# Convolutions of one half issued back to back, v activated straight into its buffer

**Trace summary.** How to read it: one execution, slowest core, us unless ns; L and a number is a source line. 1 busy time by engine, 2 the same in 40 slices (tenths; PEclk the granted TensorE clock), 3 DMA queues, 4 the chain that set the end, 5 groups by cost and what they waited for, 6 DMA issues and landing times.

```text
span 26152.4 us, 373198 instructions; the slowest of 8 cores (25724.8 to 26152.4 us)
## 1 busy us (share of the span) xinstructions
PE 15911.0 (61%) x114070; PEld 11092.6 (42%) x114070; DVE 9108.8 (35%) x19225; ACT 10710.3 (41%) x28080; POOL 6214.5 (24%) x9602
## 2 busy tenths in 40 slices
PE   5666666666666668887455554455444554446878
PEld 4555555555555543333333333333333333333333
DVE  2222222222222221111544445444544445442222
ACT  3444444444444431111445544555555555542222
POOL 2111111111111110000433444434433334430000
PEclk7677777777777767777666566666666666667888
DMA  1000000000000020001000000000000000002000
GB/s 24 7 9 7 9 7 9 7 9 7 9 9 7 9 41 26 26 26 35 7 7 6 7 7 7 6 8 7 7 7 7 6 7 7 7 7 51 26 33 25
DMA packets 125381, 353.85 MB, mean 14 GB/s; under 512 B 17620, under 2 KB 45852, under 8 KB 123436
## 3 DMA queue, kind: packets, MB, share of 16 engines
q1 hardware_dynamic: 82316, 275.27, 3.1%
q0 software_dynamic: 41120, 54.70, 1.4%
HBM read 247.49 MB, written 137.12 MB: 15 GB/s over the span
## 4 chain that ended last, share of the span: by engine, by line
PE 52%; ACT 16%; issue 12%; DVE 10%; POOL 9%; DMA 1%; DVEq 0%; ACTq 0%; another core or an unknown queue 0%; POOLq 0%; SPq 0%
PE ps L234 50%; ACT arena L247 8%; POOL arena L250 7%; ACT arena L263 5%; DVE arena L250 4%; ACT L247 4%; DVE arena L259 3%; DVE arena L254 2%; PE ps L237 2%; POOL arena L254 1%; DVE arena L265 0%; DVEq L115 0%; ACTq L115 0%; POOL arena L265 0%; DMA arena<-ffn_w_gate 0%
## 5 line engine op out<-in xcount | busy, mean ns | idle before, releaser
L234 PE MATMUL ps<-arena 128*128 128x128 bf16 (+7 forms) x108758 | 15384.5, 308 | 7257.9 <-POOL arena L250 2921.3
L234 PEld LDWEIGHTS ps<-arena 128*128 128x128 bf16 (+3 forms) x108758 | 10642.0, 134 | 11933.4 <-issue 9868.0
L250 POOL TENSOR_TENSOR arena<-arena 128x128 f32<-128x128 f32 (+8 forms) x5932 | 4857.9, 843 | 6038.2 <-ACT arena L247 3537.3
L250 DVE TENSOR_TENSOR arena<-ps,arena 128x256 f32<-128x256 f32 (+8 forms) x5814 | 2670.8, 461 | 7073.8 <-PE ps L234 4667.7
L263 ACT CAST arena<-ps 128x256 bf16<-128x256 f32 (+4 forms) x9738 | 3209.2, 376 | 2665.1 <-PE ps L234 2399.1
L247 ACT ACT_TABLE_LOAD x1587 | 2036.1, 1283 | 3396.4 <-PE ps L234 2860.5
L263 ACT COPY arena<-ps 128x256 f32<-128x256 f32 (+6 forms) x5380 | 1829.1, 367 | 3715.1 <-PE ps L234 3049.9
L237 PE MATMUL ps<-arena 128*128 128x128 bf16 (+3 forms) x5312 | 706.6, 284 | 2970.6 <-DVE arena L254 1603.3
L250 DVE TENSOR_TENSOR arena<-arena 128x128 f32<-128x128 f32 (+9 forms) x1518 | 2038.5, 1373 | 346.0 <-POOL arena L250 267.3
L247 ACT ACTIVATE arena<-arena 128x128 f32<-128x128 f32 (+7 forms) x4621 | 1545.8, 367 | 1246.2 <-DVE arena L250 593.9
L247 ACT ACTIVATE arena<-ps,arena 128x128 f32<-128x128 bf16 (+6 forms) x3432 | 1221.4, 395 | 1942.1 <-PE ps L237 1498.4
(11 more groups left out here) (27 smaller groups left out, 1626.0 us busy)
## 6 DMA issues: line engine op xcount, KB each, us to landing
hscr<-arena SPq DMA_DIRECT2D x192, 512.0 KB, 2.6
arena<-hscr SPq DMA_DIRECT2D x192, 512.0 KB, 4.0
arena<-x_prompt SPq DMA_DIRECT2D x64, 512.0 KB, 3.5
y_prompt<-arena SPq DMA_DIRECT2D x64, 512.0 KB, 2.9
arena<-ffn_w_gate POOLq DMA_DIRECT2D x16, 704.0 KB, 29.1
arena<-ffn_w_up POOLq DMA_DIRECT2D x16, 704.0 KB, 58.5
arena<-ffn_w_down POOLq DMA_DIRECT2D x44, 256.0 KB, 80.1
arena<-gdn_w_in POOLq DMA_DIRECT2D x8, 1028.0 KB, 37.4
```

The lines of the kernel that those rows point to most:

```text
L234: P.op("pe", lambda e: e.matmul(out, lhsT, rhs, start=start, stop=stop), reads, writes)
L250: P.op(eng, lambda e: e.tensor_tensor(out, in0, in1, op), reads, writes)
```

**Old kernel.**

- median of 13 runs: 26362.95 us
- profiled execution: its time, its span: 26154.01 us, 26152.4 us
- spans of the 8 cores: 25724.8 to 26152.4 us
- PE busy: 15911.0 us (61%)
- ACT busy: 10710.3 us (41%)
- DVE busy: 9108.8 us (35%)
- POOL busy: 6214.5 us (24%)
- ACT_TABLE_LOAD, whole kernel: x1587, 2036.1 us, mean 1283 ns

**Task.**

```python
qkv, new_buf = causal_short_conv(qkv, conv_buf, conv_w)   # 4 taps
qkv = jax.nn.silu(qkv.astype(f32))
q, k, v = jnp.split(qkv, [GDN_KDIM, 2 * GDN_KDIM], axis=-1)
q = l2_normalize(q.reshape(B, T, GDN_HEADS, GDN_DK)) * GDN_DK ** -0.5
k = l2_normalize(k.reshape(B, T, GDN_HEADS, GDN_DK))
v = v.reshape(B, T, GDN_HEADS, GDN_DV)
...
o_seg, S = gdn_chunk_scan(blk(q), blk(k), blk(v), blk(g), blk(beta), S)
```

**Change tried.** In each half the three convolutions are issued one after another into three PSUM banks, then three SiLUs; v's SiLU writes `vT` in bf16 itself. Then q is normalised, then k, each in a turn of its own. The turns of a half stay four; the single `sq` buffer stays.

```diff
                 for half in range(2):
+                        bvs = []
                         for g4 in (half, 2 + half, 4 + half):
...
-                            sl = g4 % 2
-                            act(tmpc[sl][:, :, :n], bv[:, :, :n], AF.Silu, [br], [Rtmpc[sl]])
-                            if g4 < 4:
-                                tt("pool", sq[0][:, :, :n], tmpc[sl][:, :, :n], tmpc[sl][:, :, :n], ALU.mult,
-                                   [Rtmpc[sl]], [Rsq[0]])
...
-                            else:
-                                cp("pool", vT[:, half * 4:(half + 1) * 4, :n], tmpc[sl][:, :, :n], [Rtmpc[sl]], [RvT[half]])
+                            bvs.append((bv, br))
+                        act(tmpc[0][:, :, :n], bvs[0][0][:, :, :n], AF.Silu, [bvs[0][1]], [Rtmpc[0]])
+                        act(tmpc[1][:, :, :n], bvs[1][0][:, :, :n], AF.Silu, [bvs[1][1]], [Rtmpc[1]])
+                        act(vT[:, half * 4:(half + 1) * 4, :n], bvs[2][0][:, :, :n], AF.Silu, [bvs[2][1]], [RvT[half]])
+                        yield None
+                        for qk in range(2):
+                            g4 = half + 2 * qk
+                            tt("pool", sq[0][:, :, :n], tmpc[qk][:, :, :n], tmpc[qk][:, :, :n], ALU.mult,
+                               [Rtmpc[qk]], [Rsq[0]])
...
+                            act(tmp2[qk][:, :, :n], b2v[:, :, :n], AF.Ln, [b2r, Rc], [Rtmp2[qk]], bias=eps_t[:, 0:1])
+                            act(tmp2[qk][:, :, :n], tmp2[qk][:, :, :n], AF.Exp, [Rtmp2[qk]], [Rtmp2[qk]], scale=-0.5)
+                            if qk == 0:
+                                stt(qkn[:, g4 * 4:(g4 + 1) * 4, :n], tmpc[0][:, :, :n], 128.0 ** -0.5, tmp2[0][:, :, :n],
+                                    ALU.mult, ALU.mult, [Rtmpc[0], Rtmp2[0]], [Rqkn[g4]])
+                            else:
+                                tt("pool", qkn[:, g4 * 4:(g4 + 1) * 4, :n], tmpc[1][:, :, :n], tmp2[1][:, :, :n], ALU.mult,
+                                   [Rtmpc[1], Rtmp2[1]], [Rqkn[g4]])
                             yield None
```

More of the change, by code:

```diff
@@ new lines, in cd_gen @@
+                            bvs.append((bv, br))
[7 more added lines that the diff above has]
+                               [Rtmpc[qk]], [Rsq[0]])
+                            b2, b2r = bank()
+                            b2v = b2.rearrange("p (a b) -> p a b", a=4, b=128)
+                            if n == 128:
+                                mm(b2, ones_b, sq[0].rearrange("p a b -> p (a b)"), True, True, [Rc, Rsq[0]], [b2r])
+                            else:
+                                for j in range(4):
+                                    mm(b2v[:, j, :n], ones_b, sq[0][:, j, :n], True, True, [Rc, Rsq[0]], [b2r])
+                            act(tmp2[qk][:, :, :n], b2v[:, :, :n], AF.Ln, [b2r, Rc], [Rtmp2[qk]], bias=eps_t[:, 0:1])
[6 more added lines that the diff above has]
+                                   [Rtmpc[1], Rtmp2[1]], [Rqkn[g4]])
```

**Estimate beforehand.** It took a chain of waits through one engine at a time as the bound; 8.4 plus 5.5 gave 13.9 us of a tile's 142.7, 890 us over 64 tiles, so 25,470 us, with 8 chances in 10 for 25,180 to 25,780.

**After the run.** Faster: a run takes 4.8% less time than it did.

The changed kernel takes 25166.42 us (median of 11 runs, 24777.24 to 25313.1), the kernel before 26382.72 us (median of 49 runs). The ratio is 0.9518 (95% interval 0.9445 to 0.9591): 4.8% faster. By the medians 1,216 us were saved, by the ratio about 1,272 us (0.0482 x 26,383); the prediction had 890 us. The ratio compares only executions in which no part of the chip was slowed by a lower granted clock, so it isn't the quotient of the two medians.

The account below looks back on a forecast made before the run.

Parts of the forecast that it names:

- Half 0: 8.4 us saved: Half 0, 11.9 us from q's last normalisation step to v's transposes: only k's Ln, Exp, product, transposes stay, some 3.5 us.
- The chain of a half holds five table loads: ScalarE in each half: switching between SiLU and the Ln/Exp pair puts five loads of 1.28 us on the chain.
- Added where less idle time keeps TensorE's clock up: TensorE: less idle time may keep its clock up and add to the saving; no size given.
- Half 1: 5.5 us saved: Half 1, 26.8 us: loses three loads (3.8 us), v's copy and a SiLU, but q's square queues on GpSimd.
- The queue on GpSimd: Half 1: q's square stands behind the solver's mask products, five products, 3.76 us; before, only k's did.
- The way to slower: Denser matmuls cut a tile's clock from 0.78 to 0.65, PE grows 18 us, time 26,600 us; slower: chance 0.02.

**Why the prediction was right and where it was wrong.**

The direction and the place were right, the size was not: the prediction had 13.9 us saved per tile and 25,470 us with a lower end of 25,180 us; 19.5 us of a tile's 142.8 us were saved, in 64 full tiles, and the kernel takes 25,166 us.

The main cause of the gain is that the three groups of a half (q, k and v) no longer run one after another. Before, each had its own table load before the SiLU and waited for the buffer of the one before. The part of the gain that this brings without any load saved was measured with a small SiLU put behind each Exp of the changed kernel, so that it has as many loads as the kernel before: it took 25,626 us and its tile 130.0 us, so 12.8 of the 19.5 us remain (a higher granted clock, told below, has a part in them). The other 6.8 us are what eight loads fewer bring in the new order, with up to 0.8 us for the small SiLUs themselves. With the three convolutions and SiLUs issued together, and v still taken through GpSimd's copy, the kernel took 25,210 us, ratio 0.9597 (0.9516 to 0.9678). The whole change has 0.9518, and the two intervals overlap.

What a load is worth depends on the order. In the old order six loads taken out of half 0 (a copy in place of each SiLU) shortened it by 7.67 us, all of 6 x 1.28 us; in the new order one of four put back into half 0 ran beside GpSimd's product and cost nothing.

The new order is two things, another order of issue and a buffer for each group, and they were taken apart only for v. k's own buffer in the old order wasn't tried. Before, ScalarE waited 0.87 us for q's product before it could begin k's load; two such waits in a tile put k's buffer at some 1.8 us, an estimate from that wait.

Point by point:

- "Half 0: 8.4 us saved" was right as far as it went. After q's Exp, k's Ln, Exp, product and transposes took about 3.5 us, as forecast. The stretch from the gates to the solver's first Exp lost 10.2 us, because it ends with a table load that the sum didn't have.
- "The chain of a half holds five table loads" is the first step that failed. It held six: v's SiLU left its table behind, and the next Exp, the solver's, had to fetch another. The trace of before had that load in front of both first Exps of a tile (that of pairs 0 and 1 and that of pairs 2 and 3), and in the changed kernel both are gone; from the last of half 0's transposes to the Exp the median on core 2 fell from 3.58 to 2.30 us, one load. That is 2 x 1.28 = 2.6 of the 5.6 us that the sum was short. The count of the loads, 528 fewer or eight in a tile where the prediction took six, says the same.
- "Added where less idle time keeps TensorE's clock up" is the second: it was named, and put at nothing in the sum. In the solver's piece behind half 1, from the last of v's transposes to the first Exp of pairs 2 and 3, the kernel before took 27.0 us where the granted clock, as a share of 2.4 GHz, was below 0.97 (29 of 42 tiles on core 2) and 25.5 us in its other tiles; the changed kernel ran 48 of 49 tiles there at 0.97 or more. That is about 1.5 us of a tile. Stretches without any edit became 0.4 and 0.5 us shorter, at granted clocks of 0.84 for 0.83 and 0.94 for 0.89; that this comes from the clock too is likely and not shown.
- "Half 1: 5.5 us saved" was close for the chain that it speaks of: from the solver's first Exp to the last of v's transposes the median on core 2 fell from 21.65 to 16.74 us, by 4.9 us. The queue on GpSimd was forecast rightly: the solver's four mask products and q's square in one run of 3.77 us, and q's Ln behind them. The whole stretch lost 8.2 us (48.63 to 40.44): 4.9, the missed load of 1.28, the 1.5 us of the clock, and some 0.5 us whose cause stays open.
- The way to slower that the prediction feared, a lower granted clock from denser matmuls, did not come in the tile: its clock on core 2 went from 0.78 to 0.83.
- Writing v straight into its buffer was not judged on its own. In the old order it took 6.2 us off the tile of core 2 (3.5 us of the two chains and 2.0 us behind them at a higher granted clock) and gave a ratio of 0.9931 (0.9866 to 0.9997), since it frees v from k's product and from the copy, which ended the half. In the new order v is no longer last, the copy runs between two squares, and the direct write adds nothing that the intervals show.

The sum with what was missed: 13.9 + 2.6 (two loads) + 1.5 (clock behind half 1) + 0.9 (stretches without an edit) + 0.5 (the rest of half 0, 10.2 - 8.4 - 1.28) - 0.6 (half 1's chain, 4.9 for 5.5) + 0.5 (open) = 19.3 us, beside 19.5 us measured.

The Trainium skill's page "ScalarE: Activation LUTs" says in "Table sets: the hidden batching unit" that Ln and Exp share a set, so that going from one to the other needs no load. The traces agree: no load stands between the two in any of these kernels; before, k's Exp began 0.78 us after k's Ln, which takes 0.69 us. The same page, in "What ACT_TABLE_LOAD costs", gives about 1283 ns for a load and another 1380 ns of draining, about 2.66 us for every change. The first figure is the trace's; the second isn't seen here, as a load taken off the chain was worth 1.28 us (7.67 us for six), and the measurement decides.

**What to carry to other kernels.**

Count table changes around a ring, through the next piece of code: the last function of one block decides whether the first function of the next must fetch its table. Where several groups run the same short chain through several engines, issue the same step of all groups together before going on, with a buffer for each: the loads are then shared, and one group's steps run beside another's. Price a load or a copy by where it stands: at the end of a chain it counted in full, in the middle of a batch, beside another engine's work, it cost nothing. Where tiles of one kernel run the same stretch at two granted clocks, their difference (here 27.0 and 25.5 us) prices the clock before the change is made.

**What the hardware showed that was not expected.**

The same work took quite different times at different granted clocks, within one execution and between cores. The first feed-forward phase, which the change doesn't touch, took 2,402 us on core 2 in the profiled execution of before and 2,752 us in that of the changed kernel. Windows inside that phase, the kernel before:

```profile
9600.00:11800.00 2200.00, 1820.59 (x8636) 855.15 (x8803) 433.19 (x778) 425.46 (x867) 0.00 (x0) 0.91 0.08 28
```

and the changed kernel:

```profile
8400.00:10900.00 2500.00, 2130.69 (x8588) 930.46 (x8751) 426.90 (x762) 418.36 (x847) 0.00 (x0) 0.78 0.07 25
```

PE is busy for 83% and 85% of the stretch in both, at a granted clock of 0.91 and of 0.78; the levels are 1.2 GHz and 2.4 GHz, and these are means over the stretch. The change isn't needed for it: in the same execution of before, core 0 went through that phase in 2,396 us and core 7 in 2,771 us. In the profiled execution of the changed kernel all eight cores took 2,742 to 2,791 us; whether a shorter DeltaNet phase makes that likelier isn't shown. A single execution can so hide or feign 350 us here, and the tile's stretches, read beside their granted clock, were the better measure.
